# Expert combination of a mixer, expert and feed-forward layer: 160 in place of 128 tokens leave the dense products

## What was changed

32 more tokens (128 to 159) leave the dense products and form a second sparse group. For this group the partitions hold quarters: partition 32 q + t holds slots 32 q to 32 q + 31 of token 128 + t, so that its 128 slots per token take 32 more gathers of all 128 partitions. `chosen` has 160 columns; the second group has a sum of its own in `totals`, and 32 columns of `merge` add the four quarters. The dense products read and write 352 columns in place of 384; the routing table, the loads of `unit` and `route` and the product on VectorE still cover 384 tokens. The pacing formula is unchanged, with `n_slots` = 160.

```diff
+EXTRA = 32
+PARTS = P // EXTRA
...
-                        if t == 2 and n == TURN_AT:
-                            act.wait_ge(S["listed"], 3)
-                            each = SPARSE * SLOTS // P
-                            for part in range(P // SPARSE):
-                                act.dma_start(chosen[part * SPARSE:(part + 1) * SPARSE],
+                        if t == 3 and n == TURN_AT:
+                            act.wait_ge(S["listed"], 2)
+                            each = SLOTS // PARTS
+                            for part in range(PARTS):
+                                act.dma_start(chosen[part * EXTRA:(part + 1) * EXTRA, :, SLOTS:],
                                               listed[:, :, part * each:(part + 1) * each]).then_inc(parted, 16)
...
                     if t == 1:
-                        list_chosen()
+                        list_chosen(0, SPARSE, chosen[:, :, :SLOTS])
+                    if t == 2:
+                        list_chosen(1, EXTRA, listed[:])
...
-                    act.copy(g_hi[:, j, :], prod[:, i % 2, :]).then_inc(hid_high, 1)
+                    act.copy(g_hi[:, j, EXTRA:], prod[:, i % 2, EXTRA:]).then_inc(hid_high, 1)
...
-                    dve.tensor_tensor(g_lo[:, j, :], prod[:, i % 2, :], g_hi[:, j, :].bitcast(F32), ALU.subtract
+                    dve.tensor_tensor(g_lo[:, j, EXTRA:], prod[:, i % 2, EXTRA:], g_hi[:, j, EXTRA:].bitcast(F32), ALU.subtract
...
                 def add_row(n):
                     dve.wait_ge(rows_landed[n % V], 16 * (n // V + 1))
                     dve.wait_ge(row_added, n)
-                    if n:
-                        done = dve.scalar_tensor_tensor(total[:], rows[:, n % V, :], weight[:, n:n + 1], total[:],
+                    total = totals[:, n // SLOTS, :]
+                    if n % SLOTS:
+                        done = dve.scalar_tensor_tensor(total, rows[:, n % V, :], weight[:, n:n + 1], total,
                                                         ALU.mult, ALU.add)
...
-                for part in range(P // SPARSE):
-                    pool.wait_ge(merge_ready, part + 1)
-                    pool.affine_select(out=merge[:], in_=merge[:], compare_op=ALU.not_equal, fill=1.0,
-                                       base=-part * SPARSE, pattern=[[-1, SPARSE]], channel_multiplier=1
+                whole, parts = merge[:, :SPARSE], merge[:, SPARSE:]
+                pool.affine_select(out=whole, in_=whole, compare_op=ALU.not_equal, fill=1.0, base=0,
+                                   pattern=[[-1, SPARSE]], channel_multiplier=1).then_inc(merge_ready, 1)
+                for part in range(PARTS):
+                    pool.wait_ge(merge_ready, part + 2)
+                    pool.affine_select(out=parts, in_=parts, compare_op=ALU.not_equal, fill=1.0,
+                                       base=-part * EXTRA, pattern=[[-1, EXTRA]], channel_multiplier=1
...
-                        done = three_products(pe, y_ps[f][:, SPARSE:], b_hi[:, j, cols], b_lo[:, j, cols], g_hi[:, j, :],
-                                              g_lo[:, j, :], first, last, skip=True)
+                        done = three_products(pe, y_ps[f][:, SPARSE + EXTRA:], b_hi[:, j, cols], b_lo[:, j, cols],
+                                              g_hi[:, j, EXTRA:], g_lo[:, j, EXTRA:], first, last, skip=True)
...
-                    pe.matmul(y_ps[f][:, :SPARSE], total[:, f * P:(f + 1) * P], merge[:], start=False, stop=False,
-                              skip_group_check=True)
+                    for group, tokens in enumerate((slice(0, SPARSE), slice(SPARSE, SPARSE + EXTRA))):
+                        pe.matmul(y_ps[f][:, tokens], totals[:, group, f * P:(f + 1) * P], merge[:, tokens],
+                                  start=False, stop=False, skip_group_check=True)
```

More of the change, by code:

```diff
@@ L1941, in route_tokens @@
         total = c.sb("rt_total", [P, PEER_HEADS])
-        token = c.sb("rt_token", [P, 1])
+        token = c.sb("rt_token", [P, 2])
         places = c.sb("rt_places", [SPARSE, 2, SLOTS])
-        listed = c.sb("rt_listed", [SPARSE, 3, SLOTS], U32)
+        listed = c.sb("rt_listed", [EXTRA, 3, SLOTS], U32)
         banks = [c.ps(f"rt_bank{i}", [P, SEQ]) for i in range(4)]
@@ L1958, in _ @@
                 stream.sync_groups(sp, 0, units // RING)
-                sp.wait_ge(parted, 16 * (P // SPARSE))
+                sp.wait_ge(parted, 16 * PARTS)
             @block.gpsimd
@@ L2073, in keep, with list_chosen @@
                                     ).then_inc(S["stored"], 1)
[L2075 to L2085, removed]
+                def list_chosen(t, count, to):
+                    dve.wait_ge(S["resulted"], t + 1)
+                    row, col, gate = (result[:count, i].rearrange("p h k -> p (h k)") for i in range(3))
+                    all_of([dve.scalar_tensor_tensor(places[:count, 0], row, float(N_KEYS), col, ALU.mult, ALU.add),
+                            dve.scalar_tensor_tensor(places[:count, 1], col, float(N_KEYS), row, ALU.mult, ALU.add)])
+                    all_of([dve.tensor_scalar(places[:count, 1], places[:count, 1], float(SEQ), token[:count, t:t + 1],
+                                              ALU.mult, ALU.add)])
+                    indices = dve.tensor_copy(to[:, 0:2, :], places[:count])
+                    gates = dve.tensor_copy(to[:, 2, :].bitcast(F32), gate)
+                    if t == 1:
+                        indices.then_inc(S["listed"], 1)
+                        gates.then_inc(S["listed"], 1)
                 small = [P, PEER_HEADS, PEER_TOPK]
@@ L2280, in vector @@
         dve.wait_ge(self.hid0_high, 1)
-        dve.tensor_tensor(self.g_lo[:, 0, :], self.prod[:, 0, :], self.g_hi[:, 0, :].bitcast(F32), ALU.subtract
+        dve.tensor_tensor(self.g_lo[:, 0, EXTRA:], self.prod[:, 0, EXTRA:], self.g_hi[:, 0, EXTRA:].bitcast(F32), ALU.subtract
                           ).then_inc(self.hid0_split, 1)
@@ L2301, in combine_experts @@
         rows = c.sb("cb_rows", [P, V, D])
-        total = c.sb("cb_total", [P, D])
+        totals = c.sb("cb_totals", [P, 2, D])
         units_of = c.sb("cb_units_of", [P, n_slots])
         weight = c.sb("cb_weight", [P, n_slots])
-        merge = c.sb("cb_merge", [P, SPARSE])
+        merge = c.sb("cb_merge", [P, SPARSE + EXTRA])
         scaled = c.sb("cb_scaled", [P, then_plain.ahead, SEQ])
@@ L2369, in _ @@
                 dve.sem_inc(b_split, J + 1)
-                dve.wait_ge(parted, 16 * (P // SPARSE))
+                dve.wait_ge(parted, 16 * PARTS)
                 def body(p, n, i):
@@ L2389, in add_row @@
                     dve.wait_ge(row_added, n)
-                    if n:
-                        done = dve.scalar_tensor_tensor(total[:], rows[:, n % V, :], weight[:, n:n + 1], total[:],
+                    total = totals[:, n // SLOTS, :]
+                    if n % SLOTS:
+                        done = dve.scalar_tensor_tensor(total, rows[:, n % V, :], weight[:, n:n + 1], total,
                                                         ALU.mult, ALU.add)
                     else:
-                        done = dve.tensor_scalar(total[:], rows[:, 0, :], weight[:, 0:1], None, ALU.mult)
+                        done = dve.tensor_scalar(total, rows[:, n % V, :], weight[:, n:n + 1], None, ALU.mult)
                     done.then_inc(row_added, 1)
```

11 lines of the change are left out of this document (6 added, 5 removed).

## The program it belongs to

```python
def blk(args):
    xb, eb, gb = args
    ub = u_tab[eb]
    vb = v_tab[eb]
    a = jax.nn.gelu(jnp.einsum('td,ted->te', xb, ub, preferred_element_type=jnp.float32))
    return jnp.einsum('te,ted->td', (gb * a).astype(vb.dtype), vb)
```

## Where the time went without the edit

| | |
|---|---|
| median of 3 runs | 2918.81 us (2917.75 to 2920.42) |
| span of the profiled execution | 2920.5 us |
| TensorE busy | 2853.3 us, 98% |
| VectorE busy | 1780.5 us, 61% |
| ScalarE busy | 1052.8 us, 36% |
| GpSimd busy | 798.2 us, 27% |
| DMA | 453.03 MB, 155 GB/s over the span |

### One profiled run, no edit

One profiled execution on the slowest core, in us unless ns is written; L12 is line 12 of the kernel. 1 busy time (PEld: TensorE's weight loads), 2 busy tenths in 40 slices (PEclk: granted clock), 3 DMA queues, 4 the chain that ended last, 5 costly groups with the idle time before them and its releaser, 6 DMA issues. The chain is left out here.

```text
span 2920.5 us, 39983 instructions
## 1 busy us (share of the span) xinstructions
PE 2853.3 (98%) x14212; PEld 2445.4 (84%) x14212; DVE 1780.5 (61%) x3710; ACT 1052.8 (36%) x1500; POOL 798.2 (27%) x506
## 2 busy tenths in 40 slices
PE   8999999999999999999999999999999999999998
PEld 6776878888788888899999998888878787788887
DVE  6587466677687773048888885544245676454422
ACT  4324332333344444233333333322232336332322
POOL 0221203444433333457767650000020230000000
PEclk9999999999999999999999999999999999999999
DMA  4222333444445545479999993333244010233332
GB/s 155 79 92 83 125 108 116 141 134 150 130 152 196 195 152 206 145 286 389 361 356 361 347 371 133 101 94 101 94 117 124 29 30 1 94 94 101 94 98 69
DMA packets 181719, 453.03 MB, mean 155 GB/s; under 512 B 25553, under 2 KB 79441, under 8 KB 180434
## 3 DMA queue, kind: packets, MB, share of 16 engines
q1 hardware_dynamic: 157762, 358.73, 37.2%
q0 software_dynamic: 22528, 67.19, 5.9%
q10 hardware_dynamic: 1296, 25.36, 2.1%
HBM read 386.01 MB, written 65.01 MB: 154 GB/s over the span
## 5 line engine op out<-in xcount | busy, mean ns | idle before, releaser
L85 PE MATMUL cb_y<-cb_g_hi,s_hi 128*128 128x384 f32 x1024 | 342.2, 334 | 1.8 <-DVEq L2369 1.8
L86 PE MATMUL cb_y<-cb_g_lo,s_hi 128*128 128x384 f32 x1024 | 342.0, 334 | 0.0
L87 PE MATMUL cb_y<-cb_g_hi,s_lo 128*128 128x384 f32 x1024 | 342.0, 334 | 0.0
L644 POOL TENSOR_TENSOR s_lo<-ex_raw,s_hi 128x1024 fp32r<-128x1024 f32 x96 | 242.2, 2524 | 343.4 <-ACT s_hi L630 343.4
L85 PE MATMUL bs_ps<-x_hi,s_hi 128*128 128x512 f32 x576 | 229.0, 398 | 2.3 <-PEq L1953 2.3
L87 PE MATMUL bs_ps<-x_hi,s_lo 128*128 128x512 f32 x576 | 224.5, 390 | 0.0
L86 PE MATMUL bs_ps<-x_lo,s_hi 128*128 128x512 f32 x576 | 224.3, 389 | 0.0
L2428 POOL DMA_INDIRECT cb_rows<-in_peer_v,ex_chosen x128 | 185.5, 1449 | 68.5 <-issue 37.0
L85 PEld LDWEIGHTS cb_y<-cb_g_hi,s_hi 128*128 128x128 f32 x1024 | 192.2, 188 | 2.2 <-DVEq L2369 2.2
L86 PEld LDWEIGHTS cb_y<-cb_g_lo,s_hi 128*128 128x128 f32 x1024 | 192.2, 188 | 0.0
L87 PEld LDWEIGHTS cb_y<-cb_g_hi,s_lo 128*128 128x128 f32 x1024 | 192.2, 188 | 0.0
(11 more groups left out here) (591 smaller groups left out, 6929.2 us busy)
## 6 DMA issues: line engine op xcount, KB each, us to landing
ex_raw<-in_peer_u SPq DMA_DIRECT2D x96, 512.0 KB, 3.5
ex_raw<-in_peer_v SPq DMA_DIRECT2D x96, 512.0 KB
ffn_raw<-in_gu SPq DMA_DIRECT2D x82, 512.0 KB, 3.5
hidden<-up_out SPq DMA_DIRECT2D x128, 256.0 KB, 2.1
routing<-br_out ACTq DMA_DIRECT2D x8, 3072.0 KB, 9.3
cb_route<-routing SPq DMA_DIRECT2D x32, 768.0 KB
cb_unit<-hidden SPq DMA_DIRECT2D x128, 192.0 KB
ffn_raw<-in_down SPq DMA_DIRECT2D x42, 512.0 KB, 3.5
```

What stands on the lines that cost most here:

```text
L85: pe.matmul(out, w_high, x_high, start=first, stop=False, skip_group_check=skip)
L86: pe.matmul(out, w_high, x_low, start=False, stop=False, skip_group_check=skip)
L87: return pe.matmul(out, w_low, x_high, start=False, stop=last, skip_group_check=skip)
L644: eng.tensor_tensor(self.lo[:, s, :], self.raw[s], self.hi[:, s, :].bitcast(F32), ALU.subtract).then_inc(self.split, 1)
```

## Forecast, written ahead of the run

TensorE bounds the old kernel, GpSimd's gathers the changed one: from 1299.6, 476.6 for 148 slots, 22.0 for eight, 28.6 afterwards, ending at 1826.8. That is 22.4 us more, put on the median: 2941 us, range 2922 to 2962.

## Measured

Change in run time: +0.71%.

The changed kernel takes 2942.85 us (median of four runs, 2937.1 to 2948.1) against 2919.24 for the kernel before (median of four): 24 us slower, where 2941 was forecast. The ratio with its 95% interval, estimated from these runs, is 1.0071 [1.0055, 1.0087]; the two medians alone give 1.0081, inside it. The profiled execution, 4.5 us above the median, has a span of 2945.4 us, 24.9 more than before; 20.0 of these lie in the combination, which now runs from 1271.3 to 1825.8 us (before 1270.0 to 1804.5).

A forecast was written before the change was run, and what follows sets the result against it.

The forecast's parts named there:

- What ends last: Combination: GpSimd's gathers end last at 3.22 us per slot, a panel lasting 4.37 us against 4.16 before; chance 0.75.
- A gather waits for VectorE's instruction and then takes 0.81 us: GpSimd in the combination: a gather meeting a VectorE instruction waits for its end, then needs 0.81 us; 0.94 with VectorE idle.
- Narrower products: TensorE in the combination: 3072 products lose 13.3 ns each, 160.0 ns left, 41.0 us if nothing else ends later.
- Merge: TensorE ahead of the last panel: 16 merge instructions become 32, costing 1.7 us more.
- Buffers, not the last: Four row buffers in the combination: cycle about 11.0 us, 2.76 us per slot, near the bound but not it.
- Start of the stage: GpSimd's queue: four more selects, 2.0 us (0 to 4.3); the fifth row gather begins at 1299.6.
- End of the queue: Combination after the last gather issue: landing, add, VectorE and TensorE panels, merges, last panel, together 28.6 us; end at 1826.8.
- TensorE's idle time: Combination: TensorE idle 50 to 70 us in all, released by VectorE's low parts.
- Rival 1: Combination: GpSimd keeps up, slots below 3.07 us; faster, 2895 us with DMA as bound or 2879.5 without; chance 0.12.
- Rival 2: Combination: DMA engines end later still, capped at 365 GB/s, 4.46 us per panel, 2953 us; chance 0.08.

The follow-up runs named there:

- the relief of GpSimd: Changed kernel without the gathers of hidden values (weight is the gate squared, rows summed with wrong weights): 2902.2 us.
- the relief of the DMA engines: Changed kernel loading, from the ninth panel on, only half of the hidden values and routing, cut by columns: 2945.0 us.
- the version that wins: Changed kernel with 16 tokens more in place of 32 and the slots two panels later at either end: 2903.5 us, ratio 0.9942.

## Looking back

### Why the prediction was right, and where it was off

- **What ends last: right.** GpSimd's gathers, at 3.20 us a slot where 3.22 was taken. Shown by the relief of GpSimd (41 us faster) beside the relief of the DMA engines (nothing).
- **A gather waits for VectorE's instruction and then takes 0.81 us: right.** 0.83 in the row above, 0.78 to 0.86 in 233 of 281 gathers, and 0.18 to 0.22 us less per gather on average with short adds.
- **Narrower products: right, as far as it can be told.** The term was 41.0 us, "never collected". By itself the narrowing brought 36.5, against 39.3 forecast after the merge; the interval of that run, 29 to 50 us, holds both, and the stage of its trace is 38.7 us shorter. The straight line through 384 and 512 columns gave 160.0 ns for 352; the trace has two values, 158.4 in most panels and 166.7 in the others (below). It changed nothing here, as TensorE was covered.
- **Merge: right.** 32 instructions take 3.6 us, 1.8 more where 1.7 was taken.
- **Buffers, not the last: right**, shown with eight of them.
- **Start of the stage: right.** The fifth row gather began at 1300.97, 1.4 later than forecast. The selects cost the 2.0 us that were taken; GpSimd's first gather of the stage began 1.3 us later than before, which is outside the stage.
- **End of the queue: misses that cancel.** The last gather ended 3.4 us earlier than in the sum (1794.8 against 1798.2), since 148 slots at 3.19 us are 3.8 us less than at 3.22. The stretch from there to the end was 31.0 us in place of 28.6. The stage ends at 1825.8 for 1826.8, 21.3 us later than before for 22.4; 20.0 of these are its own length.
- **Outside the stage: not foreseen.** The stage begins 1.3 us later and 3.6 us more lie behind it. Both are within what single traces differ by: the kernels here begin the stage at 1270.0 to 1272.9 us, and from its end to the program's end they take 1109 to 1121 us, in no order that follows their edits. That the median came within 2 us of 2941 is so in part luck: the four runs alone spread over 11 us.
- **TensorE's idle time: missed in kind.** 50 to 70 us of pauses were forecast, 44 came; another 16 went into products at the lower clock behind them. The prediction had no such term and needed none, since the queue sets the end; with TensorE on the path a pause costs more than its length.
- **Rival 1, DMA at 410 GB/s, 3.97 us per panel, 2895:** this is what taking the value gathers away seems to uncover, at 400 to 404 GB/s, 4.07 us and 2902. A peak of one window was a little too good a price for a steady rate.
- **Rival 2, 365 GB/s as a cap: wrong.** The 365 of the earlier trace rows were demand, as argued; the same mix moved 404. The share of 1.00 to 1.04 in both told nothing, since it read 1.00 at 303 GB/s too. The Trainium skill's 358 GB/s per core (DMA: Bandwidth & Descriptors, Specifications) is, by the same page's section Bandwidth, about what each of two cores gets while both stream; this program runs on one, and the 358 were no limit to it: 40 us at 404.

### What to carry to other kernels

When work moves from the fullest engine to others, price it on each queue that it joins, per item and at the rate at which the shortened engine will ask: here 1.36 slots of 3.2 us, 4.35 us, against 3.84 us for TensorE's panel, and 1.22 slots, 3.91 us by the same price and 4.04 as measured, against 4.00 for the version that wins. To find out which of two full resources ends last, relieve each alone and make sure in the trace that the relief is one: one relief here made the transfers slower, another brought a new stall. An in-order engine that serves a late stream and an early one passes the lateness on, so begin the late stream's use only when its first items are there.

### What the runs showed of the hardware

- **TensorE's clock after a pause.** In the changed kernel the granted clock fell to the lower level eight times within the stage, each time behind a pause of TensorE of 2.1 to 5.8 us (one other pause of 2.1 us was followed by no fall), and products then started about 293 ns apart in place of 159: 16 us in all, a third of what the pauses themselves cost. Before there was none in the stage.
- **Two paces of one matmul.** 352-column products start 158.4 ns apart in some stretches (3.80 us for 24) and 166.7 in others (4.00 us), at a granted clock of 1.00 in both. The pace changes only at a pause and holds until a later one, at 166.7 for up to nine panels in the changed kernel. TensorE in the changed kernel, 24 products apart, first in a fast and then in a slow stretch:

```profile
1333.46 0.32 PE L87 MATMUL cb_y<-cb_g_hi,s_hi 128*128 128x352 f32 x1
...
1337.26 0.32 PE L87 MATMUL cb_y<-cb_g_hi,s_hi 128*128 128x352 f32 x1
...
1399.88 0.33 PE L87 MATMUL cb_y<-cb_g_hi,s_hi 128*128 128x352 f32 x1
...
1403.88 0.33 PE L87 MATMUL cb_y<-cb_g_hi,s_hi 128*128 128x352 f32 x1
```

  Products of 368 columns took 166.7 at the full clock throughout. What chooses the pace stays open.
- **Loads to 64 partitions** (0 to 63) saved the DMA engines nothing, with 27% fewer bytes on the queue at 56.9% of their time for 58.9%, and slowed down what ran beside them (4096-byte packets 217 for 171 ns).
- **TensorE without instructions.** Weight loads 0.72 us apart with no wait among them, in every kernel whose adds were short; cause open.
- **A gather on GpSimd beside VectorE.** 0.95 us where VectorE is idle; where one of its instructions is under way, until that ends and 0.8 us more, for 4 bytes per partition as for 4096.
